# A recurrent chain whose small solves are reordered on all engines: identity sums in TensorE, evictions and the decay scan moved

**Profile.** How to read it: one execution, slowest core, us unless ns; L and a number is a source line. 1 busy time by engine, 2 the same in 40 slices (tenths; PEclk the granted TensorE clock), 3 DMA queues, 4 the chain that set the end, 5 groups by cost and what they waited for, 6 DMA issues and landing times.

```text
span 3008.6 us, 53727 instructions
## 1 busy us (share of the span) xinstructions
PE 2897.1 (96%) x20734; PEld 2334.7 (78%) x20734; DVE 2014.3 (67%) x3882; ACT 823.6 (27%) x2010; POOL 298.5 (10%) x528
## 2 busy tenths in 40 slices
PE   8999988889999999998999999999999999999997
PEld 7888766667775677786888888888888877878776
DVE  4444466668997433189676666767666689787887
ACT  1000144431128433114222222222222233222234
POOL 0000011100002455151000000000000000000002
PEclk9999999999999999999999999999999999999999
DMA  7322100013212999702323323233232335242221
GB/s 193 82 76 81 32 11 11 11 45 87 82 50 89 282 283 284 238 18 68 127 96 105 128 73 131 85 120 106 96 131 71 116 116 190 97 134 90 90 90 74
DMA packets 338066, 322.62 MB, mean 107 GB/s; under 512 B 20601, under 2 KB 323686, under 8 KB 336408
## 3 DMA queue, kind: packets, MB, share of 16 engines
q1 hardware_dynamic: 323284, 278.66, 29.6%
q0 software_dynamic: 14528, 40.52, 4.2%
HBM read 296.37 MB, written 22.74 MB: 106 GB/s over the span
## 4 chain that ended last, share of the span: by engine, by line
PE 46%; DVE 5%; issue 1%; ACT 1%; POOL 0%; DVEq 0%; POOLq 0%; ACTq 0%
PE ps L1465 46%; POOL BIG L3746 0%; DVE BIG L2987 0%; DVE BIG L2995 0%; PE ps L1750 0%; DVE BIG L2908 0%; DVE DA L2877 0%; DVE DA L2883 0%; DVE DA L2888 0%; DVE DA L2903 0%; PE ps L1459 0%; DVE DA L2893 0%; DVE DA L2885 0%; DVE BIG L2880 0%; DVE DA L2895 0%
## 5 line engine op out<-in xcount | busy, mean ns | idle before, releaser
L1465 PE MATMUL ps<-BIG,UA 128*128 128x272 f32 x2288 | 539.0, 392 | 0.4 <-ACT UV L2151 0.4
L1465 PEld LDWEIGHTS ps<-BIG,UA 128*128 128x128 f32 x2288 | 434.6, 190 | 90.6 <-issue 1.1
L1465 PE MATMUL ps<-XT,UA 128*128 128x272 f32 x1400 | 332.7, 393 | 0.0
L1465 PEld LDWEIGHTS ps<-XT,UA 128*128 128x128 f32 x1400 | 266.9, 191 | 55.4
L1465 PE MATMUL ps<-BIG,DA 128*128 128x272 f32 x1200 | 293.7, 393 | 9.8 <-ACT UV L2252 3.7
L1465 PEld LDWEIGHTS ps<-BIG,DA 128*128 128x128 f32 x1200 | 226.5, 190 | 60.2 <-issue 12.4
L793 PE MATMUL ps<-XT,W 128*128 128x272 f32 x768 | 178.7, 393 | 0.7 <-ACT W L1895 0.7
L793 PEld LDWEIGHTS ps<-XT,W 128*128 128x128 f32 x768 | 145.5, 190 | 34.5 <-issue 4.8
L3736 POOL COPY CVT<-GP 128x2 f32<-128x2 f32 x44 | 15.5, 351 | 1000.8 <-DVE GP L3185 818.2
L1465 PE MATMUL ps<-BIG 128*128 128x272 f32 x432 | 108.8, 393 | 2.6 <-DVE BIG L3097 2.5
L870 PE MATMUL ps<-BIG,W 128*128 128x272 f32 x416 | 99.8, 393 | 0.0
(11 more groups left out here) (667 smaller groups left out, 5359.1 us busy)
## 6 DMA issues: line engine op xcount, KB each, us to landing
BIG<-in_w_up_dram SPq DMA_DIRECT2D x176, 512.0 KB, 5.5
W<-in_w_in_dram SPq DMA_DIRECT2D x38, 1024.0 KB, 5.7
BIG<-in_w_down_dram SPq DMA_DIRECT2D x96, 384.0 KB, 3.8
W<-in_cache_k_dram SPq DMA_DIRECT2D x128, 128.0 KB, 3.2
W<-in_cache_k_dram POOLq DMA_DIRECT2D x128, 128.0 KB, 3.5
W<-in_cache_v_dram SPq DMA_DIRECT2D x128, 128.0 KB, 3.4
W<-in_cache_v_dram POOLq DMA_DIRECT2D x128, 128.0 KB, 3.4
h_keep<-H SPq DMA_DIRECT2D x22, 544.0 KB, 2.7
```

Of the source, the lines that this page charges most:

```text
L1465: last = nc.tensor.matmul(ps[:, bank, 0:HALF], weights[:, k], x[:, k], start=start and k == 0, stop=k == kc - 1, skip_group_check=not start)
```

**Starting point.**

| What | Value |
|---|---|
| time, median of 3 | 3015.55 us (3010.99 to 3018.84) |
| profiled execution, its own time | 3010.3 us |
| span of the profile | 3008.6 us |
| TensorE matmul busy | 2897.1 us (96%) |
| VectorE busy | 2014.3 us (67%) |
| ScalarE busy | 823.6 us (27%) |
| GpSimd busy | 298.5 us (10%) |
| recurrent stage, 375 to 684 us: TensorE busy | 260.08 us of 309.00 us |
| recurrent stage: VectorE, ScalarE busy | 198.47 us, 139.11 us |

**Reference program.**

```python
def step(S, inp):
    r_t, w_t, k_t, v_t, kk_t, a_t = inp
    sa = jnp.einsum('bhij,bhj->bhi', S, -kk_t)
    S = (S * w_t[:, :, None, :] + sa[..., :, None] * (kk_t * a_t)[..., None, :]
         + v_t[..., :, None] * k_t[..., None, :])
    return S, jnp.einsum('bhij,bhj->bhi', S, r_t)
...
x1 = layer_norm(DN_ALPHA * x + mix, ln1_g, ln1_b)
```

**Change tried.**

- The decay scan (`decay_sums`) and the bonus product follow the sums `IX` of the m2 step on VectorE, and still stand ahead of the evictions of m4; the key update moves one step up (`updated_keys`), and `square_floor` to before the evictions of m.
- In step m4 eight more 64-column products for each set add the identity in PSUM (`"added"`); VectorE's separate sums `N4 = MM + eye` are gone.
- VectorE's part of the eviction of b3 is gone: ScalarE copies the whole.
- In m and m2 VectorE copies both sets and then makes both sums.
- On TensorE s3 and v alternate by set and each piece of the next pair moves up by one place, so that none follows b3.
- ScalarE takes `gate` after m2 and `decays` after m4; before it was the other way round.
- In the norm, work on the second half's tiles is dealt anew: GpSimd scales eight tiles instead of six, ScalarE gives 14 their gain instead of 12, VectorE 2 instead of 4.

```diff
@@ -222,9 +222,8 @@
-        by_set = lambda names: [(x, s) for s in (0, 1) for x in names.split()]
-        STEPS = {"solve_pe": in_turn("s3 v n4 p3 m m2 m4 b3 g"), "solve_act": in_turn("m m2 m4 b3"),
-                 "solve_dve": in_turn("n2 p2 p3") + by_set("m ix") + by_set("m2 ix2") + by_set("m4 n4") + in_turn("b3 g")}
+        STEPS = {"solve_pe": [("s3", 0), ("v", 0), ("s3", 1), ("v", 1)] + in_turn("n4 p3 m m2 m4 b3 g"), "solve_act": in_turn("m m2 m4 b3"),
+                 "solve_dve": in_turn("n2 p2 p3 m ix m2 ix2 m4 g")}
@@ -325,11 +324,11 @@
         MEANS, SQUARES, SCALES = [[ps[:, bank, 0:HALF] for bank in banks] for banks in ((4, 1), (5, 6), (6, 6))]
         norm_pool, NORM_POOL = S["rope_chain"], len(ROPE_TILES)
         NORM_STEPS = ["c4l", "c5l", "c6l", "c7l", "c12l", "c13l", "c14l", "c15l", "m4l", "m5l", "m6l", "m7l", "c8l", "c9l", "c10l", "c11l", "m8l", "m9l",
-                      "m10l", "m11l", "c0l", "c1l", "c2l", "c3l", "c12h", "c13h", "c14h", "c15h", "c8h", "c9h", "c10h", "c11h",
-                      "c0h", "c1h", "c2h", "c3h", "m12h", "m13h", "m14h", "m15h", "m8h", "m9h",
-                      "c4h", "c5h", "c6h", "c7h", "m4h", "m5h", "m6h", "m7h", "g4h", "g5h", "g6h", "g7h"]
+                      "m10l", "m11l", "c0l", "c1l", "c2l", "c3l", "c12h", "c13h", "c14h", "c15h", "m14h", "m15h",
+                      "c8h", "c9h", "c10h", "c11h", "c4h", "c5h", "c6h", "c7h", "c0h", "c1h", "c2h", "c3h",
+                      "m8h", "m9h", "m0h", "m1h", "m2h", "m3h", "g6h", "g7h"]
         norm_step = lambda x: NORM_STEPS.index(x) + 1
-        NORM_POOLED = ["12l", "13l", "14l", "15l", "0l", "1l", "2l", "3l", "10h", "11h", "0h", "1h", "2h", "3h"]
+        NORM_POOLED = ["12l", "13l", "14l", "15l", "0l", "1l", "2l", "3l", "12h", "13h", "10h", "11h", "4h", "5h", "6h", "7h"]
         TAIL, SUMS1, CENS1 = KT // 2, KT + KT // 2, len(NORM_STEPS)
         LNF = at("LNF", [P, 3, TOK], 7552)
         G2 = at("G2", [P, KT], 10816)[:, :]
@@ -985,13 +984,14 @@
                 def products(s, *items):
 
                     for i in range(2):
-                        for at, width, lhsT, rhs in items:
+                        for at, width, lhsT, rhs, *more in items:
                             for side in BOTH:
                                 c = 2 * side + i
                                 for e in BOTH:
                                     to = ps[heads[e ^ side], 4 * s + side, at:at + 2 * width]
                                     to = to.rearrange("p (w i n) -> p w i n", i=2, n=CHUNK)[:, :, i]
-                                    last = nc.tensor.matmul(to, lhsT(c)[heads[e]], rhs(c)[heads[e]], start=True, stop=True)
+                                    last = nc.tensor.matmul(to, lhsT(c)[heads[e]], rhs(c)[heads[e]], start="added" not in more,
+                                                            stop="first" not in more, skip_group_check=True)
                     return last
 
                 for s in BOTH:
@@ -1001,14 +1001,16 @@
                         each_head(4 * s, c * CHUNK, CHUNK, NA[s][:, 0, c], NL[s][:, 0, c])
                         last = each_head(4 * s, 256 + c * CHUNK, CHUNK, NL[s][:, 0, c], NA[s][:, 0, c])
                     last.then_inc(S["solve_pe"], 1)
-                for s in BOTH:
+                    pe.wait_ge(S["gram_ev"], 8 * p + 5)
                     pe.wait_ge(S["tok_ev"], 4 * p + (4, 2)[s])
                     for c in range(SC):
                         last = each_head(2 + s, c * CHUNK, CHUNK, NA[s][:, 1, c], KV[s][:, 1, c])
                     last.then_inc(S["solve_pe"], 1)
+                    if s == 0:
+                        next(pieces, None)
                 for s in BOTH:
                     n = 2 * p + s + 1
-                    pe.wait_ge(S["s3_ev"], 4 * p + 1 + s)
+                    pe.wait_ge(S["s3_ev"], 4 * p + 1 + 2 * s)
                     pe.wait_ge(S["gram_ev"], 4 * n)
                     pe.wait_ge(S["solve_dve"], after("solve_dve", "n2", n, s))
                     products(s, (0, 64, lambda c: NN[s][:, 1, c], lambda c: NN[s][:, 0, c]),
@@ -1022,7 +1024,7 @@
                 for s in BOTH:
                     n = 2 * p + s + 1
                     pe.wait_ge(S["solve_dve"], after("solve_dve", "p3", n, s))
-                    pe.wait_ge(S["s3_ev"], 4 * p + 3 + s)
+                    pe.wait_ge(S["s3_ev"], 4 * p + 2 + 2 * s)
                     products(s, (0, 64, lambda c: P3T[s][:, c], lambda c: NL[s][:, 1, c]),
                              (128, 64, lambda c: NL[s][:, 1, c], lambda c: P3T[s][:, c]),
                              (256, 128, lambda c: P3T[s][:, c], lambda c: TB[s][:, 0:2, c])).then_inc(S["solve_pe"], 1)
@@ -1040,15 +1042,16 @@
                     n = 2 * p + s + 1
                     pe.wait_ge(S["solve_act"], after("solve_act", "m2", n, s))
                     pe.wait_ge(S["solve_dve"], after("solve_dve", "m2", n, s))
-                    products(s, (128, 64, lambda c: M2[s][:, 0, c], lambda c: M2[s][:, 1, c]))
+                    products(s, (128, 64, lambda c: M2[s][:, 0, c], lambda c: M2[s][:, 1, c], "first"),
+                             (128, 64, lambda c: id64, lambda c: id64, "added"))
                     pe.wait_ge(S["solve_dve"], after("solve_dve", "ix2", n, s))
                     products(s, (256, 128, lambda c: IX[s][:, c], lambda c: TB[s][:, 0:2, c])).then_inc(S["solve_pe"], 1)
                 next(pieces, None)
                 for s in BOTH:
                     n = 2 * p + s + 1
                     pe.wait_ge(S["solve_act"], after("solve_act", "m4", n, s))
-                    pe.wait_ge(S["solve_dve"], after("solve_dve", "n4", n, s))
-                    products(s, (256, 128, lambda c: N4[s][:, c], lambda c: By[s][:, :, c])).then_inc(S["solve_pe"], 1)
+                    pe.wait_ge(S["solve_dve"], after("solve_dve", "m4", n, s))
+                    products(s, (256, 128, lambda c: MM[s][:, 1, c], lambda c: By[s][:, :, c])).then_inc(S["solve_pe"], 1)
                 next(pieces, None)
                 def state(g):
                     return (6, 7, 2)[g % 3], 0, CHUNK
@@ -1076,12 +1079,10 @@
                             bank, at = (4 + side, 256) if s else (2 + side, 0)
                             yield each_head(bank, at + i * 128, 128, TB[s][:, 0, c], TB[s][:, 2:4, c], cross=side)
                 pe.wait_ge(S["solve_act"], after("solve_act", "b3", 2 * p + 1, 0))
-                pe.wait_ge(S["solve_dve"], after("solve_dve", "b3", 2 * p + 1, 0))
                 for last in transition(0):
                     pass
                 last.then_inc(S["solve_pe"], 1)
                 pe.wait_ge(S["solve_act"], after("solve_act", "b3", 2 * p + 2, 1))
-                pe.wait_ge(S["solve_dve"], after("solve_dve", "b3", 2 * p + 2, 1))
                 own = transition(1)
                 if p + 1 < PAIRS:
                     pe.wait_ge(S["bonus_ev"], p + 2)
@@ -1856,12 +1857,11 @@
                 for s in BOTH:
                     act.wait_ge(S["solve_pe"], after("solve_pe", "s3", 2 * p + s + 1, s))
                     nc.scalar.activation(NN[s], bank(4 * s), ACT.Copy).then_inc(S["s3_ev"], 1)
-                for s in BOTH:
                     act.wait_ge(S["solve_pe"], after("solve_pe", "v", 2 * p + s + 1, s))
                     nc.scalar.activation(TB[s][:, 1], bank(2 + s)[:, 0], ACT.Copy).then_inc(S["s3_ev"], 1)
+                    if more:
+                        low_rank(p + 1, s)
                 if more:
-                    low_rank(p + 1, 0)
-                    low_rank(p + 1, 1)
                     decay_scale(p + 1)
                     nc.scalar.preload_act_table_set("natural_log_exp_and_others")
                 for s in BOTH:
@@ -1873,15 +1873,16 @@
                     act.wait_ge(S["solve_pe"], after("solve_pe", "m2", 2 * p + s + 1, s))
                     nc.scalar.activation(chunks(M2_TB[s][:, 0:4], 0), parts_x(s, 0), ACT.Copy).then_inc(S["solve_act"], 1)
                 if more:
-                    decays(p + 1)
+                    gate(p + 1)
                 for s in BOTH:
                     act.wait_ge(S["solve_pe"], after("solve_pe", "m4", 2 * p + s + 1, s))
                     nc.scalar.activation(chunks(MM_B[s][:, 1:4], 0), parts_x(s, 1), ACT.Copy).then_inc(S["solve_act"], 1)
                 if more:
-                    gate(p + 1)
+                    decays(p + 1)
                 for s in BOTH:
                     act.wait_ge(S["solve_pe"], after("solve_pe", "b3", 2 * p + s + 1, s))
-                    nc.scalar.activation(chunks(TB[s][:, 0:2], 0), parts_x(s, 2), ACT.Copy).then_inc(S["solve_act"], 1)
+                    nc.scalar.activation(TB[s][:, 0:2].rearrange("p k (b c) n -> p k b (c n)", b=2),
+                                         ps[:, 4 * s:4 * s + 2, 256:512].rearrange("p b (k m) -> p k b m", m=P), ACT.Copy).then_inc(S["solve_act"], 1)
                 if p + 2 < PAIRS:
```

(52 more changed lines are left out.)

**Estimate beforehand.** It took handovers between TensorE, VectorE and ScalarE in the recurrent stage, not either throughput alone, as the bound. A gain of 1.5 us a pair, 10.5 us over seven pairs, plus about 1 us in the last gave 3004.0 us, range 2993 to 3016.

**Effect.** Faster: a run takes 1.3% less time than it did.

The kernel after takes 2975.67 us, the median of four runs (2970.30 to 2977.93 us), against 3013.27 us before on the same chip. The ratio is 0.9874, with a 95% interval of 0.9847 to 0.9902: 37.6 us less. The profiled execution took 2974.05 us, its span is 2972.4 us.

The account below looks back on a forecast made before the run.

Parts of the forecast that it names:

- 1.5 us a pair: Recurrent stage: the net gain claimed for each pair, 10.5 us over seven pairs, and about 1 us in the last.
- a wait of 2.15 us: TensorE's idle time ahead of b3, 2.15 us in the pair shown, claimed to be filled by the bonus piece.
- 0.9 us for the identity products: Step m4 on TensorE: a pair's sixteen identity products were claimed to cost 0.9 us at most.
- the bonus sums that leave the way from b3 to the transitions: Bonus piece no longer between b3 and the transitions: claimed to save about 0.5 us a pair.
- the pieces moved forward: Head sums ahead of m may wait for ScalarE's tanh, the second s3 comes later: 0.2 us lost a pair.
- The sum N4 off the path for an identity product: Between m4 and b3: removes VectorE's 0.42 us sum; waits for it were 13.7 us in nine.
- each step starts about 2 us late: Work moved ahead of ready products loses 1 us in eight pairs, 3023.5 us; chance of over 0.3% slower 0.11.
- ScalarE's longer copy: Eviction of b3: takes back some 0.6 us of the 2.0 us before the transitions, mostly hidden behind the second set's b3.
- The norm: Norm's new deal of work: first gains may start earlier, the last end where they did; no gain claimed.

**Why the prediction was wrong.**

The prediction was 3004.0 us, 11.5 us faster than before, with a range of 2993 to 3016 us. The kernel takes 2975.67 us against 3013.27 us, 37.6 us faster. The direction was right, the size was not. The 11.5 us came from 1.5 us a pair; the pair shown in the traces fell by 6.13 us, from 38.89 to 32.76 us. Term by term: up to the start of b3 the prediction gained 1.25 us (a wait of 2.15 us less 0.9 us for the identity products), and from the start of m4 to there the pair fell by 2.64 us. For the bonus sums that leave the way from b3 to the transitions it gained 0.5 us, and that stretch fell by 2.70 us. For the pieces moved forward it lost 0.2 us, and the steps up to m4 fell by 1.00 us. The stretch behind the transitions, which it left out, grew by 0.21 us.

**The main cause.** Between the start of m4 and the start of the transitions a pair took 9.81 us before and takes 4.47 us after; this stretch gives 5.34 of the 6.13 us. In it VectorE and ScalarE used to do work for the next pair (scan, keys, exponentials of the decays) ahead of the evictions of m4, TensorE stood idle 2.15 us before b3, and the bonus sums then followed b3. The change puts the key update into an earlier step and the exponentials behind the evictions (the scan and the bonus product still stand ahead of them, and VectorE's first m4 copy starts 1.94 us after m4 instead of 4.56 us), fills the idle time with the bonus sums, and drops VectorE's sum; with no long idle time left TensorE also keeps its full clock. Undone one by one, starting from the changed kernel, the places of TensorE's pieces with ScalarE's tanh passes cost 16.6 us, the identity products 11.4 us, the split of the b3 eviction 2.4 us, each uncertain by about 10 us (an estimate from the intervals), so that the last is not told from nothing. Done alone, starting from the kernel before, the key update brought 4 us by the ratio of the runs (6 us by their medians), and with ScalarE's decays moved as well 17 us (14 us). The parts overlap, so these numbers don't add up to the whole.

**The clock: missed.** The prediction has no term for it. It took only 0.5 us for the bonus sums leaving the way from b3 to the transitions, where they took 2.18 us. The profile of before had the answer: the same shape took 1.18 us elsewhere in the pair (the head sums), and the granted clock of the two pairs shown was 0.91 and 0.96. From 479.5 to 485.5 us it was 0.50, the lower of the two levels; it fell within the idle time of 2.15 us ahead of b3. With three products of constants in that idle time and no wait removed, the kernel was 10.0 us faster (ratio 0.9965, 0.9953 to 0.9978) and the bonus sums took 1.19 us. So about a quarter of the 37.6 us is the clock, and the rest is waits and order. The 10.0 us were measured in the kernel before; in the changed one the granted clock was 1.00 over the whole recurrent stage (375 to 647 us).

**The sum N4 off the path for an identity product: the step was right, its size wrong.** The prediction took off the 2.15 us wait for the sum, which is indeed gone, and charged 0.9 us for the products. With VectorE's sum back and no identity products the m4 step took 1.51 us (503.92 to 505.43 us), with them 1.97 us (500.52 to 502.49 us): they cost 0.46 us, half of what was charged. And the 0.4 us sums held back more than b3: with them back, VectorE's product of the bonus sums with the values came later, the second set's transitions waited 1.47 us for it instead of 0.52 us, and in two pairs the clock fell. The kernel with the sum back and without the products took 11.4 us more than the changed one.

**The pieces moved forward: charged as a small loss, in fact a gain.** The prediction took 0.2 us off for head sums ahead of m and named "each step starts about 2 us late" as the way to the other side. In the pair shown m started 0.17 us later and m2 already 0.19 us earlier, although 1.18 us of head sums now stand ahead of m. Two things made room. The first low-rank product now stands between the two sets of s3 and v, where TensorE used to wait 1.08 us for VectorE's mask (6.8 us in seven such waits before, 0.5 us in one after):

```profile
501.02 2.02 PE L939 MATMUL ps<-BIG 64*64 64x64 f32 x62 [1.08 <-DVE WORK L2523]
```

```profile
487.48 0.73 PE L814 MATMUL ps<-BIG,WORK 64*128 64x272 f32 x4
488.14 1.56 PE L938 MATMUL ps<-BIG 64*64 64x64 f32 x46
```

And before, ScalarE's tanh passes, its scaling and a table load of 1.28 us ended just before its eviction of m, so that VectorE's sum waited 1.79 us for that eviction. After, the table load ends at 494.79 us, ahead of the end of the first products of m at about 495.1 us. ScalarE's gate copy now stands ahead of its evictions of m4 and does not hold them up: it ends at 501.25 us, and the first of them starts at 501.72 us. With the pieces put back and the gate copy left ahead of m4, b3 waited 1.09 us for it. (The Trainium skill, "ScalarE activation tables: per-element evaluation and per-set limits", What a function is on this engine, puts one load between functions of different sets at 1283 ns; both traces show 1.28 us.)

**From b3 to the transitions: the direction was right, the size too small.** Of 2.0 us between the end of b3 and the transitions the prediction let ScalarE's longer copy take some back. From start to start it went from 4.09 to 1.39 us, 2.70 us less, for the bonus sums left (2.18 us at the lower clock, in the way from b3 to the transitions), and b3 itself went from 1.98 to 1.10 us without a wait between its sets and at full clock. Who evicts b3 matters little: with the split copy back the kernel took 2.4 us more than the changed one by the ratios.

**The norm: given nothing, and it gave nothing.** From VectorE's first token sum to the next one it is 10.72 us before (1369.76 to 1380.48 us) and 10.79 us after (1332.26 to 1343.05 us). TensorE started its gained tiles earlier and then waited 5.0 us instead of 2.5 us for the same sums.

The weights on the outcome were fair in direction (0.57 for faster), but the range left out the case that several engines' delays in one stretch end together. It wasn't tried how much of the 16.6 us is TensorE's order and how much ScalarE's tanh passes, since the one can't be moved without the other: the evictions of s3 would wait for a piece that waits for them. Nor was anything run with the pieces, VectorE's head sum floor and ScalarE's gate copy put back together, with VectorE's new order in m and m2 alone, or with s3 and v alone alternating. So which order on which engine brings how much of what is not clock stays open in part.

**What to carry to other kernels.**

Where engines hand a short chain to one another, look for the step with the longest idle time, and follow every engine that feeds it: with one engine's side work moved, the next engine's became the limit (4 to 6 us from one move, 14 to 17 us from two). Put the side work of the busiest engine for matmuls into that idle time, and move its readers on the other engines with it. Compare the length of the same shape across the trace before adding up a path: 2.18 against 1.18 us was the sign here that the clock had fallen, the granted clock of that window showed it, and then an idle time costs more than its own length.

**What was not expected of the hardware.**

- TensorE's granted clock fell from 1.00 to 0.50 in an idle time of 2.15 us, although TensorE was 96% busy over the whole kernel, and stayed there for over 6 us, of which TensorE was busy for more than 5. After the same idle time in the next pair it was low for about 3 us. An idle time of 1.56 us with the key update alone moved also came with a fall; idle times of 0.86 us (exponentials moved too) and 0.58 us (idle time filled) did not.
- With VectorE's sum back, pairs of equal order and equal records had the fall or not (0.95 against 1.00, with a longest wait of 1.47 us in each), and with the pieces put back an idle time of 1.51 us left the clock at 1.00 over all six pairs looked at. The length of one idle time therefore doesn't decide it alone.
- More matmuls can make a kernel faster: six records of constants a pair, 1.64 us of work, brought 10.0 us over seven pairs.
